# A triangular inverse built from 64-wide blocks instead of 128-wide matrices, in the RWKV-7 recurrence of a hybrid decoder layer

## The diff under test

The inverse of a 128 by 128 unit triangular matrix is its two 64 by 64 diagonal inverses and one block beside them. The changed kernel keeps `ti`, `tt` and `xx` as 64-wide: partitions 0 to 63 hold the first diagonal block of a head and partitions 64 to 127 the second. Five doublings run on these blocks, each float32 product now 64 by 64 by 64: the first block uses array rows and columns 0 to 63, the second rows and columns 64 to 127, alternating within a head. A sixth step makes the block beside the diagonal alone. A new full tile `ttf` holds the 128 by 128 result: VectorE zeroes it once, ScalarE copies the two diagonal blocks into it, VectorE the third. The transposes become products with the 64-wide identity. `ysq` and `ydev` get memory of their own instead of lying in `xx`. TensorE's loop over tiles 0 to 6 is written out.

```diff
-        ti = mb.put("ti", [P, RH, P])
-        tt = mb.put("tt", [P, RH, P])
+        ti = mb.put("ti", [P, RH, HD])
+        tt = mb.put("tt", [P, RH, HD])
+        ttf = mb.put("ttf", [P, RH, P])
...
 # ScalarE, behind squash(i + 1)
+                for g in range(2):
+                    act.wait_ge(sem(f"tt_ready{g}"), 7 * i + 6)
+                for d in range(2):
+                    q = slice(d * HD, (d + 1) * HD)
+                    nc.scalar.activation(ttf[q, :, q], tt[q], ACT.Copy).then_inc(sem("tt_diag"), 1)
...
 # VectorE
+                four = lambda bank_: bank_[:, 0:4 * HD].rearrange("p (h t) -> p h t", h=4)
-                    TT_(tt[:, hs], nq[:, hs, 0], C("lv0t").unsqueeze(1).broadcast_to([P, 4, P]), ALU.mult)\
-                        .then_inc(sem("tt_low"), 1)
+                    for d in range(2):
+                        q = slice(d * HD, (d + 1) * HD)
+                        last = TT_(tt[q, hs], nq[q, hs, 0, q],
+                                   C("lv0t", 0, HD)[q].unsqueeze(1).broadcast_to([HD, 4, HD]), ALU.mult)
+                    last.then_inc(sem("tt_low"), 1)
...
-                for lv in range(6):
+                for lv in range(5):
...
+                low, high = slice(0, HD), slice(HD, P)
+                for g in range(2):
+                    hs = slice(4 * g, 4 * g + 4)
+                    dve.wait_ge(sem(f"mm_x{g}"), 6 * i + 6)
+                    nc.vector.tensor_copy(xx[high, hs], four(bank[4 + g])[high]).then_inc(sem(f"x_ready{g}"), 1)
+                dve.wait_ge(sem("tt_zero"), 1)
+                for g in range(2):
+                    hs = slice(4 * g, 4 * g + 4)
+                    dve.wait_ge(sem(f"mm_tt{g}"), 6 * i + 6)
+                    nc.vector.tensor_copy(ttf[low, hs, high], four(bank[6 + g])[low]).then_inc(sem(f"tt_ready{g}"), 1)
...
 # TensorE, f = (rows 0 to 63, rows 64 to 127), cut(h) = 64 columns of a bank
-                            last = pe.matmul(bank[4 + g][:, h * P:(h + 1) * P], nq[:, 4 * g + h, 0], ti[:, 4 * g + h],
-                                             start=True, stop=True)
+                            for q in f:
+                                last = pe.matmul(bank[4 + g][q, cut(h)], nq[q, 4 * g + h, 0, q], ti[q, 4 * g + h],
+                                                 start=True, stop=True)
...
+                        for h in range(4):
+                            for q in f:
+                                last = pe.matmul(bank[2 + g][q, cut(h)], tt[q, 4 * g + h], xx[q, 4 * g + h],
                                                  start=True, stop=True)
...
+                low, high = f
+                for g in range(2):
+                    pe.wait_ge(sem(f"t_ready{g}"), 6 * i + 6)
+                    for h in range(4):
+                        last = pe.matmul(bank[4 + g][high, cut(h)], nq[low, 4 * g + h, 0, high], ti[low, 4 * g + h],
+                                         start=True, stop=True)
+                    last.then_inc(sem(f"mm_x{g}"), 1)
+                for g in range(2):
+                    pe.wait_ge(sem(f"x_ready{g}"), 6 * i + 6)
+                    pe.wait_ge(sem(f"tt_ready{g}"), 7 * i + 6)
+                    for h in range(4):
+                        last = pe.matmul(bank[6 + g][low, cut(h)], xx[high, 4 * g + h], tt[high, 4 * g + h],
+                                         start=True, stop=True)
+                    last.then_inc(sem(f"mm_tt{g}"), 1)
...
+                pe.wait_ge(sem("tt_diag"), 2 * i + 2)
...
-            with pe.Fori(0, NT - 1) as i:
+            for i in range(NT - 1):
```

More of the change, by code:

```diff
@@ L77 @@
 _at = 0
-for _n, _w in (("ident", P), ("bd", P), ("su", P), ("iu", P), ("sl", P), ("lv0", P), ("lv0t", P), ("lvl", 6 * P),
+for _n, _w in (("ident", P), ("bd", P), ("su", P), ("iu", P), ("lv0t", HD), ("lvl", 5 * HD), ("idc", HD),
                ("prev", P), ("cur", P), ("cur2", P), ("prevcur", 0), ("scan", 4 * P), ("eps", 4), ("mones", P)):
@@ L124, in constants @@
     put("iu", (i <= j) * 1.0)
-    put("sl", (i > j) * 1.0)
-    low = (i // 2 == j // 2) & (i > j)
-    put("lv0", low * 1.0)
-    put("lv0t", low.T * 1.0)
-    for k in range(1, 7):
+    r = np.arange(P)[:, None] % HD
+    q = np.arange(HD)[None, :]
+    put("lv0t", ((r // 2 == q // 2) & (r < q)) * 1.0)
+    put("idc", (r == q) * 1.0)
+    for k in range(1, 6):
         b = 1 << k
-        put("lvl", ((i // (2 * b) == j // (2 * b)) & (i // b > j // b)) * 1.0, (k - 1) * P)
+        put("lvl", ((r // (2 * b) == q // (2 * b)) & (r // b > q // b)) * 1.0, (k - 1) * HD)
     put("prev", np.where(j >= i, 0.0, NEG))
@@ L1086, in _ @@
             nc.vector.memset(sm[:], 0.0).then_inc(sem("s_zero"), 1)
+            nc.vector.memset(ttf[:], 0.0).then_inc(sem("tt_zero"), 1)
             def kk_start(i):
@@ L1191, in rwkv @@
                         dve.wait_ge(sem(f"mm_x{g}"), 6 * i + lv + 1)
-                        TT_(xx[:, hs], bank[4 + g][:].rearrange("p (h t) -> p h t", h=4),
-                            C("lvl", lv * P).unsqueeze(1).broadcast_to([P, 4, P]), ALU.mult)\
+                        TT_(xx[:, hs], four(bank[4 + g]), wide4("lvl", lv * HD), ALU.mult)\
                             .then_inc(sem(f"x_ready{g}"), 1)
@@ L1652, in rwkv @@
                                 last.then_inc(sem(name), 1)
+                cut = lambda h: slice(h * HD, (h + 1) * HD)
                 for g in range(2):
@@ L1656, in rwkv @@
                     for h in range(4):
-                        last = pe.transpose(bank[2 + g][:, h * P:(h + 1) * P], tt[:, 4 * g + h], C("ident"))
+                        for q in f:
+                            last = pe.matmul(bank[2 + g][q, cut(h)], tt[q, 4 * g + h], C("ident")[q, q],
+                                             start=True, stop=True)
                     last.then_inc(sem(f"mm_t{g}"), 1)
-                for lv in range(6):
+                for lv in range(5):
                     for g in range(2):
@@ L1670, in rwkv @@
                         pe.wait_ge(sem(f"tt_ready{g}"), 7 * i + lv + 1)
-                        if lv < 5:
-                            for h in range(4):
-                                last = pe.matmul(bank[2 + g][:, h * P:(h + 1) * P], tt[:, 4 * g + h], xx[:, 4 * g + h],
+                        for h in range(4):
+                            for q in f:
+                                last = pe.matmul(bank[2 + g][q, cut(h)], tt[q, 4 * g + h], xx[q, 4 * g + h],
                                                  start=True, stop=True)
-                            last.then_inc(sem(f"mm_t{g}"), 1)
+                        last.then_inc(sem(f"mm_t{g}"), 1)
@@ L1676, in rwkv @@
                         for h in range(4):
-                            last = pe.matmul(bank[6 + g][:, h * P:(h + 1) * P], xx[:, 4 * g + h], tt[:, 4 * g + h],
-                                             start=True, stop=True)
+                            for q in f:
+                                last = pe.matmul(bank[6 + g][q, cut(h)], xx[q, 4 * g + h], tt[q, 4 * g + h],
+                                                 start=True, stop=True)
                         last.then_inc(sem(f"mm_tt{g}"), 1)
+                low, high = f
@@ L1680, in rwkv @@
                 for g in range(2):
                     pe.wait_ge(sem(f"tt_ready{g}"), 7 * i + 7)
+                pe.wait_ge(sem("tt_diag"), 2 * i + 2)
                 for h in range(RH):
                     last = pe.matmul(bank[2][f[h % 2], (h // 2) * P:(h // 2 + 1) * P], atm[:, h * HD:(h + 1) * HD],
-                                     tt[:, slot(h)], start=True, stop=True)
+                                     ttf[:, slot(h)], start=True, stop=True)
                 last.then_inc(sem("pe_tile"), 1)
@@ L1694, in rwkv @@
                 for h in range(RH):
-                    pe.matmul(bank[4][:, h * HD:(h + 1) * HD], tt[:, slot(h)], gv[:, h * HD:(h + 1) * HD],
+                    pe.matmul(bank[4][:, h * HD:(h + 1) * HD], ttf[:, slot(h)], gv[:, h * HD:(h + 1) * HD],
                               start=(h == 0), stop=False, skip_group_check=True)
```

23 lines of the change are left out of this document (11 added, 12 removed).

## The program it belongs to

```python
def step(S, inp):
    r_t, w_t, k_t, v_t, na_t, nb_t = inp
    sa = jnp.einsum('bhij,bhj->bhi', S, na_t)
    S = S * w_t[:, :, None, :] + sa[..., None] * nb_t[:, :, None, :] + v_t[..., None] * k_t[:, :, None, :]
    return S, jnp.einsum('bhij,bhj->bhi', S, r_t)
S, ys = lax.scan(step, wkv0.astype(f32), seq)
```

## Baseline

| | |
|---|---|
| median of 3 executions | 2641.96 us |
| span of the profiled execution | 2635.1 us |
| executions' median less that span | 6.9 us |
| TensorE busy | 2152.0 us (82%) |
| VectorE busy | 1236.6 us (47%) |
| ScalarE busy | 500.5 us (19%) |
| GpSimd busy | 593.9 us (23%) |
| recurrence, by TensorE's first transpose of tile 0 and of tile 7 | 547.21 and 1256.29 us |

### One profiled run, no edit

One profiled execution on the slowest core, in us unless ns is written; L12 is line 12 of the kernel. 1 busy time (PEld: TensorE's weight loads), 2 busy tenths in 40 slices (PEclk: granted clock), 3 DMA queues, 4 the chain that ended last, 5 costly groups with the idle time before them and its releaser, 6 DMA issues.

```text
span 2635.1 us, 35716 instructions
## 1 busy us (share of the span) xinstructions
PE 2152.0 (82%) x14070; PEld 2063.4 (78%) x14070; DVE 1236.6 (47%) x1368; ACT 500.5 (19%) x976; POOL 593.9 (23%) x336
## 2 busy tenths in 40 slices
PE   0999799688988898828815777695999999978999
PEld 0999799587887787727714667685999999978998
DVE  6564023176667667515543334725566666650000
ACT  3231011212212221203012232202122212210000
POOL 1222233322112202101000121132233333322332
PEclk9999999799999999969956568897999999989999
DMA  4522322201101101341013312332121221134221
GB/s 135 152 79 82 65 81 96 70 24 50 47 3 50 50 0 50 136 203 37 2 41 137 95 35 89 105 120 80 54 72 64 72 72 66 71 119 175 89 85 63
DMA packets 108070, 205.41 MB, mean 78 GB/s; under 512 B 34897, under 2 KB 71937, under 8 KB 107137
## 3 DMA queue, kind: packets, MB, share of 16 engines
q10 hardware_dynamic: 85472, 111.21, 13.0%
q1 hardware_dynamic: 22544, 93.45, 9.9%
HBM read 152.08 MB, written 71.37 MB: 85 GB/s over the span
## 4 chain that ended last, share of the span: by engine, by line
PE 71%; DVE 11%; issue 7%; DMA 4%; ACT 3%; ACTq 2%; POOL 1%; SPq 0%; DVEq 0%; POOLq 0%
PE bank L1526 38%; PE bank L1875 9%; PE bank L1677 3%; PE bank L1574 3%; PE bank L1665 3%; PE bank L1673 3%; PE bank L1792 2%; PE bank L1807 2%; PE bank L1827 1%; DMA hlo<-hloT 1%; PE bank L1610 1%; DVE xx L1117 1%; PE bank L1800 1%; PE bank L1544 1%; DVE tt L1177 1%
## 5 line engine op out<-in xcount | busy, mean ns | idle before, releaser
L1526 PE MATMUL bank<-ahi,whi 128*128 128x344 f32 x2256 | 744.1, 330 | 74.9 <-DVE alo L1454 24.3
L1526 PE MATMUL bank<-ahi,wlo 128*128 128x344 f32 x2256 | 726.0, 322 | 0.0
L1526 PE MATMUL bank<-alo,whi 128*128 128x344 f32 x2256 | 725.5, 322 | 0.0
L415 POOL TENSOR_SCALAR whi<-wraw 128x1024 fp32r<-128x1024 f32 x130 | 143.6, 1104 | 1670.7 <-PE bank L1526 1290.4
L1526 PEld LDWEIGHTS bank<-ahi,whi 128*128 128x128 f32 x2256 | 429.4, 190 | 85.6 <-issue 37.1
L1526 PEld LDWEIGHTS bank<-alo,whi 128*128 128x128 f32 x2256 | 428.7, 190 | 6.9 <-issue 4.4
L1526 PEld LDWEIGHTS bank<-ahi,wlo 128*128 128x128 f32 x2256 | 428.5, 190 | 0.0
L417 POOL TENSOR_TENSOR wlo<-wraw,whi 128x1024 fp32r<-128x1024 f32 x130 | 341.8, 2630 | 10.9
L1875 PE MATMUL bank<-hhi,whi 128*128 128x344 f32 x528 | 171.6, 325 | 25.7 <-DMA hlo<-hloT 25.7
L1875 PE MATMUL bank<-hhi,wlo 128*128 128x344 f32 x528 | 170.9, 324 | 0.0
L1875 PE MATMUL bank<-hlo,whi 128*128 128x344 f32 x528 | 170.9, 324 | 0.0
(11 more groups left out here) (297 smaller groups left out, 3144.3 us busy)
## 6 DMA issues: line engine op xcount, KB each, us to landing
wraw<-in_wst SPq DMA_DIRECT2D x130, 512.0 KB, 3.4
hloT<-hlo_st ACTq DMA_DIRECT2D x22, 516.0 KB, 2.7
gT<-stage ACTq DMA_DIRECT2D x16, 516.0 KB, 2.7
stage<-gT ACTq DMA_DIRECT2D x16, 516.0 KB, 3.3
rwT<-stage ACTq DMA_DIRECT2D x14, 516.0 KB, 3.0
pin<-rwT ACTq DMA_DIRECT2D x8, 903.0 KB, 6.9
out_qkT<-stage ACTq DMA_DIRECT2D x12, 516.0 KB, 2.7
hlo<-hloT ACTq DMA_DIRECT2D x1, 5676.0 KB, 30.7
```

The lines of the kernel that those rows point to most:

```text
L415: nc.gpsimd.tensor_scalar(whi[:, s], wraw[:, s], 1.0, 0.0, ALU.mult, ALU.add).then_inc(sem("w_hi"), 1)
L1526: last = pe.matmul(out[:, 0:PC], wpart[a][:, s, k], apart[b][:, k, n * PC:(n + 1) * PC], start=(k == 0 and (a, b) == (0, 0)), stop=(k == K ...
```

## Expected

The tile inverse was taken as nearly all TensorE, plus one exposed VectorE wait a doubling. Savings of 13.2 us in seven tiles and 3.8 in tile 6 make 96: 2642 - 96 = 2546 us, range 2520 to 2625.

## Timing with the edit

The kernel now needs 4.1% less time.

| | median us | runs | ratio to before |
|---|---|---|---|
| before | 2641.49 | 2640.96 to 2643.16 | |
| changed | 2530.0 | 2526.7, 2527.6, 2532.4, 2540.8 | 0.9587 [0.9565, 0.9608] |

Forecast were 2546 us, in a range from 2520 to 2625. The profiled execution is the slowest of the four: 2540.83 us, a span of 2538.7 where the kernel before had 2635.1. So the two spans differ by 96.4 us, the medians by 111.5.

What follows compares the result with a forecast made beforehand.

Steps and rivals of the forecast that it cites:

- instruction, two corners: TensorE's 64 by 64 by 64 products in opposite array corners overlap: 28.5 ns each, 57 as upper bound, 27 as lower.
- doublings 1 to 3, each: In each tile's inverse: 3.3 us instead of 5.59, including 0.34 of exposed wait and 0.15 added for VectorE; saves 2.3 each.
- transposes and doubling 0: Start of each inverse, beginning at half clock: 5.85 us against 8.77, saving 2.7 after 0.2 more ahead of it.
- doubling 4: VectorE's kkn, 0.69 us, still comes ahead of the mask: 3.85 us against 5.89, saving 2.0 a tile.
- last doubling: Sixth step of the inverse, single corner, eight instructions a group: 3.04 us against 4.67, saving 1.6 a tile.
- tile 6: idle of VectorE: VectorE waits for pin before kkn; doublings 0 to 3 save nothing there, the wait grows from 55 to about 66 us.
- ScalarE's copies: Two copies into ttf, 0.6 us each, hidden by the last doubling at no cost; without it 1.2 us a tile.
- 1 (corners take turns): Corners take turns at one PSUM bank, 57 ns an instruction: gain 18 us, 2624 us; chance 0.11 together with rival 2.
- 2 (54 ns at the queue): TensorE's queue issues no faster than 54 ns: gain 27 us, 2615 us; chance 0.11 together with rival 1.
- 3 (fetch): Written-out loop bodies make TensorE wait for instruction fetch a few times a tile, 7 us: 2600 us; chance 0.05.
- 5: The pin load for tile 7 gets ahead of the cache copies, 50 us more go: 2496 us; chance 0.04.
- Rival 4: TensorE's clock stays at half in the inverse and the products behind it: slower, 2762 us; chance 0.05.

Runs made afterwards that it cites:

- the runs with the wait: SyncE issues the cache copies only after all eight pin loads landed: changed kernel 2495.1 us, kernel before 2605.3 us.
- the pieces: Cache copies cut into 48 pieces behind weight loads of the last two matrix stages: changed kernel 2459.9 us, kernel before 2585.2 us.
- the filled wait: Changed kernel with copies in 48 pieces, plus idle TensorE products in the wait ahead of each inverse: 2489.0 us for 11, 2461.6 for 6, 2461.7 without.
- eight and eight: Changed kernel with each group's products reordered, the lower block's of all four heads first, then the upper block's: 2567.5 us, ratio 0.9722.

## Looking back

### Why the prediction was right

The mechanism was right, and each size that the sum stands on can now be read:

| step | forecast | measured |
|---|---|---|
| instruction, two corners | 28.5 ns | 29 ns |
| doublings 1 to 3, each | 3.3 (3.15 worked out) | 3.08 |
| transposes and doubling 0 | 5.85 | 5.64 |
| doubling 4 | 3.85 | 3.3 |
| last doubling | 3.04 | 3.07 |
| tile 6: idle of VectorE | 66 | 62.7 |
| tile 6: `kkn` to the product behind the inverse | 7.9 | 7.4 |

- *A doubling.* The 0.15 us that I added for VectorE were wrong. Its six operations need 2.5 of 3.08 us and the mask starts when X is there. The exposed wait is 0.20 us, not 0.34: VectorE's first mask begins about 0.25 us after the last product's start, not 0.31, and the next product 0.06 after its end, not 0.13. Together 0.66 us a tile in three doublings.
- *Doubling 4* was mis-sized most. I had let all of `kkn`, 0.69 us, delay the next product; TensorE waits 0.53 us there, 0.33 more than in the other doublings. VectorE had the other half to spare.
- *The sum.* From the first transposes to the end of tile 7's inverse the profiles differ by 106.9 and 105.8 us, where 96 were forecast. In the first of them tile 0 gives 14.6, tiles 1 to 5 give 15.6 each (15.1 in the inverse, 14.8 in tile 3's) instead of 13.2, tile 6 gives 3.2 instead of 3.8, and tile 7 11.1: 13.8 in its inverse, less 2.7 for half clock behind tile 6. Then about 6 us went back at half clock behind tile 7, and 5 and 2 in the stages after it. The sum had no term for half clock outside the inverse. That the profiled pair ends 96.4 us apart, just the forecast, is luck: two misses cancel. The medians differ by 111.5; the two profiled executions of the changed kernel, 2540.8 and 2534.8 us, are above its median of 2530.0, and none at or below it was profiled, so where the rest lies is not shown. By the medians the forecast of 2546 was 16 us too high; with 2530.0 the range held it.
- *ScalarE's copies* take 1.28 us for two, as forecast at 0.6 each. In tile 7 they end at 1183.13 and L1720 waits for VectorE's copy, 0.56 us: hidden.
- *A reading.* "TensorE idles 57 us for VectorE's mask" was wrong: 55.4 of the 57.1 us are the one wait in tile 6, where the mask itself waits for `pin`; the other six are 0.27 each. The sum did not use it.
- *Tile 6* is shown, by the runs with the wait and with the pieces. What I hadn't priced there are TensorE's two waits without a releaser, 4.2 us; in the changed kernel they come out of the wait for `pin`, which is a part of why VectorE idles 62.7 us and not 66 (the forecast's own savings in doublings 0 to 3, 2.7 + 6.9, added to 55.1 make 64.7).

The rivals: 1 (corners take turns) and 2 (54 ns at the queue) are refuted by 29 ns in one bank. 3 (fetch): waits of its kind, with the cause not shown, are in tile 6 alone, and hidden. 5 may happen in single runs. Rival 4 did not occur, but the argument that I had against it was the wrong one. I said that TensorE waits only 0.34 of 3.3 us. In one corner it waits for nothing and the clock, at half from the wait ahead of the inverse, does not come back all the same. The runs show 1.00 with products in opposite corners and 0.50 with the same number of them in one row half, at the same pace per clock; in that form, which leaves out one block of the result, the kernel was 1% slower than before. Why the clock differs between the two is not shown.

### What to carry to other kernels

Small products are worth cutting to corners if they are issued in turn to *opposite* ones: the pace doubled and the granted clock came back to full and held, which it did not in one corner or one row half; look at the clock before believing a count of instructions. Before a gain is multiplied by the number of iterations, find those whose end is set by a transfer; here moving that transfer was worth 70 us, two thirds of the change itself, and the wait has to be followed to whatever is transferred next. A gain near a percent that hangs on short stretches of half clock can move elsewhere and be lost, as it did with the filled wait.

### What the runs showed of the hardware that was not expected

- The granted clock, at 0.50 when the inverse began, stayed there for 58 us with TensorE busy for 57.85 of 58.40 us, when its products used one 64 x 64 corner, and also, for 32 us, with both column halves but rows 0 to 63 alone. With opposite corners it was 1.00 from 4 us into the inverse on.
- One corner: 58 ns an instruction at full clock, 107 at half, so a little of the 58 is not clocked by it (107 / 2 = 53.5). Two column halves at half clock: 54.
- Different row halves writing to one bank, in different partitions, ran at 29 ns an instruction. The Trainium skill, "TensorEngine Tiling (Array Packing)", Restrictions and Gotchas, says that different row tiles cannot access the same bank at once; here they did. The same partitions of one bank from both row halves weren't tried.
- An instruction for a free corner started ahead of up to three that waited for the other (eight and eight), and ahead of six at the change to a third corner (L1706 at 800.31).
- In the recurrence of the changed kernel TensorE stood still twice, 1.3 to 3.0 us each, with nothing to wait for, while the copies ran (209 GB/s in that stretch), and not without them; the kernel before, with its loop kept or written out, did not.
- A load of 0.9 MB, issued on another queue just ahead of 18 MB of copies, took 96.8 us to land instead of 7.9; in 31 us of it both queues moved 106 packets, 6.34 MB and 0.05 MB.
